# Gate columns of a second mixer: seven block products instead of eight, with added weight and token blocks

### Which function is being tuned?

```python
def second_block(x, ...):
    h = rms_norm(x, norm1_g[l])
    z = h @ w_in[l]                       # (512 x 1024) @ (1024 x 4608)
    u_pool, u_lru, u_gate = z[..., :o1], z[..., o1:o2], z[..., o2:o3]
    g_a = jax.nn.sigmoid(z[..., o3:o4])   # 1024 columns
    g_b = jax.nn.sigmoid(z[..., o4:])     # 1024 columns
    y_a = pooling_mixer(u_pool, ...) @ proj_a[l]
    y_b = rglru_mixer(u_lru, u_gate, ...) @ proj_b[l]
    x = x + (g_a * y_a + g_b * y_b) @ w_out[l]
    h2 = rms_norm(x, norm2_g[l])
    x = x + hier_moe_2(h2, ...)
    return rms_norm(x, norm_f_g)
```

### Which lines change?

For each gate chunk q (0 to 3) the weights are seen as 2 x 2 blocks: output half a (two tiles of 128 columns, p = 0 and 1) by width half b (512 channels). The tokens are seen as 2 x 2 blocks of width half by token half (256). One product of two blocks is eight matmuls of 128 x 128 on 128 x 256. Seven such products with added blocks on one or both sides take the place of the eight plain ones. The sums of weight blocks (eight instructions a chunk) and of token blocks (four in all) are made on GpSimd; ScalarE copies the first product out of PSUM and VectorE adds the other six to it, seven instructions a chunk; ScalarE then applies the sigmoid, twice a chunk, to 128 x 1024 in SBUF. The four pooling products now stand before and within chunks 1 and 2.

```diff
-POOL_AFTER = [26, 28, 30, 32]
+GATE0 = IN20 + 5
+def quarters(ap):
+    k = ap.shape[1] // 2
+    return {(a, b): ap[:, a * k:(a + 1) * k, b * HALF // 2:(b + 1) * HALF // 2] for a in range(2) for b in range(2)}
...
+    half_t = [slice(0, HALF // 2), slice(HALF // 2, HALF)]
+    b_of = quarters(m.a_t)
+    quarter = lambda ap: ap.rearrange("p (k n) -> p k n", k=4)
+    t_of = {1: quarter(x.rows_buf), 2: quarter(x.h_buf), 3: b_of[0, 1], 4: quarter(m.gate2)}
...
+    def block_of(q, a, b, p):
+        return weights_of(q)[:, 4 * b:4 * b + 4, (2 * a + p) * P:(2 * a + p + 1) * P]
...
+        def part(bank, left, right):
+            for p in range(2):
+                for k in range(4):
+                    last = pe.matmul(pz[:, bank, half_t[p]], left(p)[:, k, :], right[:, k, :], start=(k == 0), stop=(k == 3))
+            return last
+
+        def gate_block(q):
+            s1, s2, s4 = (at.__getitem__ for at in s_at[q])
+            w11, w12, w21, w22 = (lambda p, a=a, b=b: block_of(q, a, b, p) for a in range(2) for b in range(2))
+            m.stream.wait(pe, GATE0 + q)
+            if q:
+                added_up(pe, q - 1, "c12")
+            else:
+                copied_out(pe, 16)
+            part(0, w11, b_of[0, 0]).then_inc(mm, 1)
+            if q:
+                added_up(pe, q - 1, "u3")
+            else:
+                copied_out(pe, 17)
+            part(1, w12, b_of[1, 0]).then_inc(mm, 1)
+            if q:
+                added_up(pe, q - 1, "c22")
+            else:
+                copied_out(pe, 18)
+            weights_added(pe, q, "s1", 1)
+            tokens_added(pe, 1)
+            part(2, s1, t_of[1]).then_inc(mm, 1)
+            if q:
+                added_up(pe, q - 1, "c21")
+            else:
+                copied_out(pe, 19)
+            weights_added(pe, q, "s2", 1)
+            tokens_added(pe, 2)
+            part(3, s2, t_of[2]).then_inc(mm, 1)
+            if q in (1, 2):
+                pooled(2 * q - 1)
+            moved_out(pe, q, "p1")
+            weights_added(pe, q, "s4", 1)
+            part(0, s4, b_of[1, 1]).then_inc(mm, 1)
+            added_up(pe, q, "c11")
+            weights_added(pe, q, "s3", 1)
+            tokens_added(pe, 4)
+            part(1, w21, t_of[3]).then_inc(mm, 1)
+            added_up(pe, q, "u2")
+            m.stream.free(part(3, w22, t_of[4]), GATE0 + q)
...
-        for n in range(N):
+        for n in range(20):
...
+        for q in range(4):
+            if q in (1, 2):
+                pooled(2 * q - 2)
+            gate_block(q)
...
-        for n in range(20, N):
-            product_of(act, n)
-            act.activation(s.merge_gate[n - 20], pz[:, n % 4, :], ACT.Sigmoid).then_inc(ev_a, 1)
...
+        for q in range(4):
+            if q in (1, 2):
+                pooled(2 * q - 2)
+            top, low = rows_at[2 * q], rows_at[2 * q + 1]
+            multiplied(act, q, "p1")
+            act.activation(top[:, :, half_t[1]], both_p(0), ACT.Copy).then_inc(ev_a, 1)
+            if q in (1, 2):
+                pooled(2 * q - 1)
+            added_up(act, q, "c12")
+            act.activation(top, top, ACT.Sigmoid).then_inc(ev_a, 1)
+            added_up(act, q, "c21")
+            act.activation(low, low, ACT.Sigmoid).then_inc(ev_a, 1)
...
+        def gate_sums(q):
+            w21 = lambda p: block_of(q, 1, 0, p)
+            s1, s2, s4 = s_at[q]
+            m.stream.wait(pool, GATE0 + q)
+            for p in range(2):
+                pool.tensor_tensor(s1[p], w21(p), block_of(q, 1, 1, p), ALU.add).then_inc(sums_r, 1)
+            for p in range(2):
+                weights_added(pool, q, "s1", p)
+                pool.tensor_tensor(s2[p], s1[p], block_of(q, 0, 0, p), ALU.subtract).then_inc(sums_r, 1)
+            for p in range(2):
+                weights_added(pool, q, "s2", p)
+                pool.tensor_tensor(s4[p], block_of(q, 0, 1, p), s2[p], ALU.subtract).then_inc(sums_r, 1)
+            for p in range(2):
+                pool.tensor_tensor(w21(p), block_of(q, 0, 0, p), w21(p), ALU.subtract).then_inc(sums_r, 1)
+
+        pool.wait_ge(ev, 8)
+        pool.tensor_tensor(t_of[1], b_of[0, 1], b_of[0, 0], ALU.subtract).then_inc(token_sums_r, 1)
+        tokens_added(pool, 1)
+        pool.tensor_tensor(t_of[2], b_of[1, 1], t_of[1], ALU.subtract).then_inc(token_sums_r, 1)
+        tokens_added(pool, 2)
+        pool.tensor_tensor(t_of[4], b_of[1, 0], t_of[2], ALU.subtract).then_inc(token_sums_r, 1)
+        pool.wait_ge(fin, NT)
+        gate_sums(0)
         for g in range(4):
+            if g == 2:
+                tokens_added(pool, 3)
+                m.stream.wait_used(pool, GATE0 - 1)
+                pool.tensor_tensor(t_of[3], b_of[1, 1], b_of[0, 1], ALU.subtract).then_inc(token_sums_r, 1)
+                pool.wait_ge(xdone, 8)
+                gate_sums(1)
             copied_out(pool, 16 + g)
...
+        m.stream.wait_used(pool, GATE0)
+        gate_sums(2)
+        pool.wait_ge(pmm, 2)
+        gate_sums(3)
...
+        for q in range(4):
+            (c11, c12), (c21, c22) = ([rows[:, :, h] for h in half_t] for rows in rows_at[2 * q:2 * q + 2])
+            moved_out(dve, q, "p1")
+            multiplied(dve, q, "p2")
+            tt(c11, c12, both_p(1), ALU.add).then_inc(ev_v, 1)
+            multiplied(dve, q, "p6")
+            tt(c21, c12, both_p(3), ALU.add).then_inc(ev_v, 1)
+            multiplied(dve, q, "p5")
+            added_up(dve, q, "u2")
+            tt(c12, c21, both_p(2), ALU.add).then_inc(ev_v, 1)
+            multiplied(dve, q, "p3")
+            added_up(dve, q, "u4")
+            tt(c12, c12, both_p(0), ALU.add).then_inc(ev_v, 1)
+            multiplied(dve, q, "p7")
+            tt(c21, c21, both_p(1), ALU.add).then_inc(ev_v, 1)
+            added_up(dve, q, "u3")
+            tt(c22, c21, both_p(2), ALU.add).then_inc(ev_v, 1)
+            multiplied(dve, q, "p4")
+            added_up(dve, q, "c22")
+            tt(c21, c21, both_p(3), ALU.add).then_inc(ev_v, 1)
```

More of the change, by code:

```diff
@@ L1688, in mix_and_route @@
     x.hs, x.h, x.ht = a[1][:, 256:512], a[1][:, 512:768], a[1][:, 768:1024].rearrange("p (k n) -> p k n", k=2)
-    x.rows_buf = a[0]
+    x.rows_buf, x.h_buf = a[0], a[1]
     key, pick, hit = sb("key", [NE, NE]), sb("pick", [NE, NE]), sb("hit", [NE, NE])
@@ L2780, in copied_out, with multiplied, added_up, moved_out @@
             eng.wait_ge(ev_a if n % 2 else ev_v, n // 2 + 1)
-        elif n < 20:
+        else:
             eng.wait_ge(ev_v, n - 7)
-        else:
-            eng.wait_ge(ev_a, n - 11)
+    MM0, EV_V0, EV_A0, SUMS0, TOKEN_SUMS0 = 15, 12, 8, 1, 4
+    sums_r, token_sums_r = zeroed, cnt_r
+    def multiplied(eng, q, what):
+        if what == "p4":
+            m.stream.wait_used(eng, GATE0 + q)
+        else:
+            eng.wait_ge(mm, MM0 + 6 * q + ("p1", "p2", "p5", "p6", "p3", "p7").index(what) + 1)
+    def added_up(eng, q, what):
+        eng.wait_ge(ev_v, EV_V0 + 7 * q + ("c11", "u2", "u4", "c12", "u3", "c22", "c21").index(what) + 1)
+    def moved_out(eng, q, what):
+        eng.wait_ge(ev_a, EV_A0 + 3 * q + ("p1", "top", "low").index(what) + 1)
+    def weights_added(eng, q, what, p):
+        eng.wait_ge(sums_r, SUMS0 + 8 * q + 2 * ("s1", "s2", "s4", "s3").index(what) + p + 1)
+    def tokens_added(eng, n):
+        eng.wait_ge(token_sums_r, TOKEN_SUMS0 + n)
+    half_t = [slice(0, HALF // 2), slice(HALF // 2, HALF)]
+    b_of = quarters(m.a_t)
+    quarter = lambda ap: ap.rearrange("p (k n) -> p k n", k=4)
+    t_of = {1: quarter(x.rows_buf), 2: quarter(x.h_buf), 3: b_of[0, 1], 4: quarter(m.gate2)}
+    par_at = m.par[:, c.scratch:c.scratch + D]
+    two = lambda ap: [quarter(ap[:, 0:HALF]), quarter(ap[:, HALF:D])]
+    heads_at = m.big[:, 12288:13312]
+    s_at = [[two(par_at), [quarter(s.pool_y[:, n, :]) for n in (0, 1)], [quarter(s.pool_y[:, n, :]) for n in (2, 3)]],
+            [two(m.mods[:, n * D:(n + 1) * D]) for n in range(3)],
+            [two(par_at), two(heads_at), two(m.mods[:, 3 * D:4 * D])],
+            [two(m.mods[:, 4 * D:5 * D]), two(m.mods[:, 5 * D:6 * D]), [quarter(s.pool[:, n, :]) for n in (0, 1)]]]
+    both_p = lambda bank: pz[:, bank, :].rearrange("p (b t) -> p b t", b=2)
+    rows_at = [s.gate[:, 2 * n:2 * n + 2, :] for n in range(4)] +               [m.mods[:, 2 * n * T:(2 * n + 2) * T].rearrange("p (b t) -> p b t", b=2) for n in range(3)] +               [heads_at.rearrange("p (b t) -> p b t", b=2)]
+    def weights_of(q):
+        return m.ring[:, (GATE0 + q) % RING, :].rearrange("p (k n) -> p k n", k=KD)
+    def block_of(q, a, b, p):
+        return weights_of(q)[:, 4 * b:4 * b + 4, (2 * a + p) * P:(2 * a + p + 1) * P]
     def early(sp):
@@ L2837, in gates_of, with pooled @@
             last.then_inc(gmm, 1)
+        def pooled(g):
+            pe.wait_ge(pin, g + 1)
+            if g == 0:
+                pe.wait_ge(aa, 16)
+            if g >= 2:
+                pe.wait_ge(pev, g - 1)
```

(15 more changed lines are left out.)

### What did one profiled run look like?

How to read it: one execution, slowest core, us unless ns; L and a number is a source line. 1 busy time by engine, 2 the same in 40 slices (tenths; PEclk the granted TensorE clock), 3 DMA queues, 4 the chain that set the end, 5 groups by cost and what they waited for, 6 DMA issues and landing times. The chain is left out here.

```text
span 1400.8 us, 19408 instructions
## 1 busy us (share of the span) xinstructions
PE 1322.7 (94%) x7876; PEld 627.2 (45%) x7876; DVE 575.9 (41%) x1236; ACT 332.1 (24%) x574; POOL 117.5 (8%) x276
## 2 busy tenths in 40 slices
PE   4999999999998996798999999999999999999997
PEld 2555536864455332233564444444444543433332
DVE  7849545535664331121758971000223542111006
ACT  5522432433111110010445651110001111111113
POOL 4100000001000110010300024000000000110000
PEclk9999999999999998899999999999999999999999
DMA  9811111064737899999641112212027388999994
GB/s 372 345 61 61 61 60 62 4 244 184 316 138 283 344 422 426 422 425 419 284 180 60 60 60 68 112 60 75 0 91 328 113 312 333 421 391 419 394 420 191
DMA packets 40938, 316.00 MB, mean 226 GB/s; under 512 B 6910, under 2 KB 6918, under 8 KB 20880
## 3 DMA queue, kind: packets, MB, share of 16 engines
q1 hardware_dynamic: 32808, 296.34, 52.7%
q0 software_dynamic: 7584, 17.33, 3.2%
q10 hardware_dynamic: 456, 1.08, 0.2%
HBM read 302.11 MB, written 22.56 MB: 232 GB/s over the span
## 5 line engine op out<-in xcount | busy, mean ns | idle before, releaser
L2821 PE MATMUL mix_ps<-y_t,store 128*128 128x512 f32 (+1 forms) x640 | 249.7, 550 | 1.4 <-ACT y_t L2902 1.4
L2821 PEld LDWEIGHTS mix_ps<-y_t,store 128*128 128x128 f32 x640 | 121.7, 190 | 126.9 <-issue 123.8
L2207 PE MATMUL m_ps<-store,par 128*32 128x512 f32 (+2 forms) x896 | 148.6, 594 | 0.0
L2207 PE MATMUL mix_ps<-store,par 128*32 128x512 f32 (+2 forms) x688 | 120.2, 619 | 24.0 <-DMA store<-in_gu 13.9
L1124 PE MATMUL mix_ps<-y_t,store 128*128 128x512 f32 x320 | 142.7, 599 | 0.0
L1124 PEld LDWEIGHTS mix_ps<-y_t,store 128*128 128x128 f32 x320 | 59.3, 190 | 71.5 <-issue 70.5
L2207 PEld LDWEIGHTS m_ps<-store,par 128*32 128x32 f32 (+2 forms) x896 | 46.1, 119 | 81.1 <-issue 81.1
L3139 DVE TENSOR_TENSOR store<-store,m_ps 128x512 f32<-128x512 f32 x8 | 5.5, 689 | 183.5 <-PE m_ps L3123 183.5
L2349 DVE TENSOR_TENSOR m2r_a<-m2r_a,m_ps 128x256 f32<-128x256 f32 x22 | 9.3, 421 | 170.8 <-ACT m2r_a L2270 170.8
L2207 PEld LDWEIGHTS mix_ps<-store,par 128*32 128x32 f32 (+2 forms) x688 | 36.3, 122 | 91.2 <-issue 91.2
L2229 PE MATMUL m_ps<-store,m2r_a 128*32 128x512 f32 (+2 forms) x448 | 76.3, 595 | 0.6 <-ACT m2r_a L2274 0.6
(11 more groups left out here) (735 smaller groups left out, 1839.3 us busy)
## 6 DMA issues: line engine op xcount, KB each, us to landing
store<-in_gu SPq DMA_DIRECT2D x54, 2048.0 KB, 15.5
store<-in_dn SPq DMA_DIRECT2D x54, 1024.0 KB, 17.2
store<-in_w_in SPq DMA_DIRECT2D x14, 2048.0 KB, 10.7
store<-in_w_ada SPq DMA_DIRECT2D x12, 2048.0 KB, 9.6
mods<-in_gu SPq DMA_DIRECT2D x10, 2048.0 KB, 13.4
mods<-in_dn SPq DMA_DIRECT2D x10, 1024.0 KB
store<-in_w_out SPq DMA_DIRECT2D x4, 2048.0 KB, 8.5
store<-y_rows SPq DMA_DIRECT2D x8, 1024.0 KB, 9.9
```

The costliest lines, as they stand in the source:

```text
L2207: last = pe.matmul(ps[who, 2 + j % 2, :], xt[:, k, who], w[:, k, :], start=(k == 0), stop=(k == KD - 1))
L2821: last = pe.matmul(pz[:, n % 4, cols], w[:, k, j * P:(j + 1) * P], m.a_t[:, k, cols], start=(k == 0), stop=(k == KD - 1))
```

### How fast was the old version?

| | before |
|---|---|
| median of 3 runs | 1405.25 us (1403.08 to 1405.41) |
| the profiled execution's own time | 1402.55 us |
| its span | 1400.8 us |
| mean granted TensorE clock | 0.985 of full speed |
| PE (TensorE matmul) busy | 1322.7 us, 94% of the span |
| PEld (weight load, overlaps PE) busy | 627.2 us, 45% |
| DVE (VectorE) busy | 575.9 us, 41% |
| ACT (ScalarE) busy | 332.1 us, 24% |
| POOL (GpSimd) busy | 117.5 us, 8% |
| HBM read and written | 302.11 MB and 22.56 MB |

### Did it help?

Change in run time: -0.98%.

| | before | after |
|---|---|---|
| median | 1404.16 us (1401.5 to 1405.41, 4 runs) | 1389.15 us (1386.01 to 1392.3, 4 runs) |
| ratio of the times, 95% interval | 1 | 0.9902 (0.9877 to 0.9927) |
| span of the profiled execution | 1400.8 us | 1387.6 us |

The kernel became faster by 1.0%, which is 13.8 us of 1404.16 by the ratio (10.3 to 17.3 us by the interval); the two medians differ by 15.0 us.

The account below looks back on a forecast made before the run. TensorE, busy all the time at the full granted clock, was taken to bound the gate stage. Saving 12.9 us there and giving back 0.5 made -12.4 us, hence 1392.8 us, range 1389.8 to 1396.5.

Parts of the forecast that it names:

- The price of the products: Gate stage on TensorE: 448 records of 256 columns take about 97.0 us instead of 109.9, giving up 12.9 us.
- The sums hidden behind TensorE: Gate stage on GpSimd: eight sums a chunk take 10.1 us against 24.3 us of TensorE, so TensorE should not wait.
- The times at which TensorE asks for the sums: Gate chunks 1 to 3: sums needed from 877, near 908 and 934 us, ready near 859, 886 and 896.
- What is given back at the end: End of gate stage: the last addition and last sigmoid, now over 128 x 1024, give back about 0.5 us.
- The strongest way to be slower: GpSimd sums on strided blocks at 3.8 us, eight taking 30 us: about 1414 us; chance of slower 0.03.
- The total: Whole kernel: -12.9 + 0.5 = -12.4 us, giving 1392.8 us, range 1389.8 to 1396.5; chance of faster 0.94.

### Why was the prediction right?

The main cause: the sixteen gate tiles need one eighth fewer columns on TensorE, and TensorE was the only thing that limited the stage. With one of the seven products of every chunk of weights made twice, so that TensorE has eight again, and all else of the change kept, the kernel took 1403.73 us, 1.0004 of the kernel before (0.9991 to 1.0018), and the trace was longer by 13.8 us between the mixer's first product and the end of the gate tiles. The changed kernel without the added product takes 1389.15 us, 0.9902 of before.

**The price of the products: right.** The prediction took 28 products of 16 records at about 0.216 us, 97.0 us, in place of 109.9, a saving of 12.9. They took 0.2157 us each, 96.7 us, and the stage with what leads to it became 13.17 us shorter. A record of 256 columns costs just over half of one of 512 (0.4293 us), and the weight load of 0.19 us that goes with each is still shorter than the record. The kernel before, with its gate tiles made in halves of 256 columns and nothing else changed, showed the same 0.2158 us a record, and 0.63 us more in all. TensorE's queue loads the next weights while a matmul runs, says the Trainium skill in "TensorE: Matmul & The Clock Gate" (section "Step-by-step: what each phase is for", the step on LDWEIGHTS); the trace agrees, with PEld busy for 82.84 us of the 95.80 and no gap on PE.

**The sums hidden behind TensorE: right for the gate stage.** The prediction gave a chunk 10.1 us on GpSimd and had the sums of chunks 1, 2 and 3 ready near 859, 886 and 896 us. They took 9.8 us and were ready at 857.1, 883.4 and 894.2. No block product waited. With nine pairs of sums a chunk in place of four, some 50 us more on GpSimd in all, the stage and what leads to it grew by only 3.75 us. The times at which TensorE asks for the sums were read too late: the prediction had 877, 908 and 934 us, but two chunks on from 877, at its own 24.3 us a chunk and with the pooling products between, come to about 903 and 928. In the trace they were 876.3, 902.2 and 927.3. The sums were still ready 18.8 us and more ahead, so the error cost nothing.

**What it left out.** It counted the sums against TensorE's need alone, and not against VectorE. Chunk 0's sums run while VectorE works for the recurrent mixer. There they took 12.6 us instead of 9.8, and VectorE's products of two SBUF tensors between 1.47 and 1.75 us instead of 0.69. Four such instructions and a scan put VectorE behind by about 4.6 us in the changed kernel. It cost nothing: the way from the mixer's first product to the first gate product takes 154.1 us in the changed kernel, and 154.0 in the kernel before (267.39 less sixteen tiles of 6.87 and four pooling products of 0.86). By the order of the work it is the four PSUM banks that take such a delay up, since TensorE needs a bank again only three tiles later; no run tested this by itself. With every sum made three times the reserve was used up: TensorE waited twice on the way, and 8.1 us were lost there, 5.9 of them in these waits and 2.2 at the lower clock that followed. The Trainium skill says in "SBUF — State Buffer" (section "Who interferes with whom") that VectorE and GpSimd hold a shared pair of ports exclusively: VectorE takes it with two SBUF inputs, against a GpSimd instruction that reads SBUF, or in a mode that uses both ports for one input. The traces agree on who is held up: VectorE's products of two SBUF tensors were, and a step with one SBUF tensor and a scalar went from 0.55 to 1.54 us, while additions with one SBUF and one PSUM input stayed at 0.69 us beside running sums, and the reciprocal at 3.35 us.

**What is given back at the end: the mechanism was right, the size was not.** The prediction put 0.5 us for the last addition and the longer sigmoid; it was 0.98 us. In the kernel before, the clock-keeping matmul ended last (at 960.04), behind the last sigmoid (959.83), and the next phase began 1.49 us later. After the change the chain of addition and sigmoid ends last, 1.99 us after the start of that matmul where it was 1.02, and the next phase again begins 1.50 us later. Splitting the last sigmoid in two took back 0.43 us of it in the trace; the kernel then took 1390.05 us, no difference from 1389.15 that the times can show. The longer wait there, 2.47 us of TensorE in place of 1.48, has a second risk that the prediction did not name. In the trace of the changed kernel the next phase's first product ran at the full clock, 3.67 us. But in three variants that waited 2.04 to 2.47 us at this place (the eighth product given back, nine pairs of sums, the sigmoid split) it was granted 0.67 to 0.69 of the clock and took 5.31 to 5.37 us. Whether the changed kernel loses these 1.6 to 1.7 us in some of its runs is open.

**The strongest way to be slower.** The prediction named sums on GpSimd of three times the price, and about 1414 us, 8.8 us more than before. With every sum made three times the kernel took 1420.66 us, 1.0145 of before, and the traces are 20.4 us apart (290.34 against 269.90 from the mixer's first product to the next phase). The mechanism is real, and its price was set too low: the forecast left out TensorE's waits ahead of the stage, while VectorE works beside GpSimd (5.9 us), and the lower granted clock after four of the waits (5.3 us in the stage and 2.2 ahead of it). The sums in the changed kernel cost 1.25 us each, so the case was not met.

**The total.** The prediction said 1392.8 us, 1389.8 to 1396.5, starting from 1405.25 us for the kernel before. The ratio of 0.9902 on that start is 1391.5 us, inside the range; the median of 1389.15 us itself lies 0.65 us under it. By the two traces the change itself is worth 13.17 - 0.98 = 12.19 us, where 12.4 were forecast. The measured times differ by 13.8 us by their ratio, with 10.3 to 17.3 us as the interval, so they agree with it. In the traces 1.34 us more lie ahead of the mixer. That they do not belong to the change was not tested by a run of its own, but the traces of unchanged code scatter by more: the mixer's first product began at 691.63 us in one trace of that code and at 687.03 in another.

### What carries over to other kernels?

Where the trace shows TensorE busy without a gap and other engines idle beside it, seven block products for eight give back their columns nearly in full: here 13.2 of the 13.7 us that an eighth of 109.9 makes, with a weight load (0.19 us) still shorter than a record of the halved width (0.216 us). Check two things for the sums on GpSimd: when TensorE asks for them, and which instructions of VectorE that read from SBUF run beside them, as both engines slow each other. Look at what ends last before a change of phase, since a chain of addition and activation behind the last product falls there in the open. Count TensorE's clock into every wait that a change may bring: after some of them the next product took 1.6 to 1.8 us longer, on top of the wait itself.

### What did the runs show of the hardware?

- VectorE and GpSimd together: a VectorE product of two SBUF tensors (128 x 512) went from 0.69 to between 1.47 and 1.78 us beside sums of 128 x 512, a convolution step (128 x 511) from 0.75 to 1.64, a scan from 1.22 to 2.17, a step with one SBUF tensor and a scalar from 0.55 to 1.54, and a GpSimd sum from 1.25 to as much as 1.9 us on average of a pair (3.85 us for two). Additions from PSUM and reciprocals did not change.
- Sums on GpSimd over blocks of a weight slot (four pieces of 128 elements a partition) cost 1.25 us, no more than 1.26 us for 512 elements in one piece.
- After waits of TensorE of 3.23, 4.08 and 4.08 us, the next product of 16 records was granted 0.67 to 0.68 of the full clock and took 5.2 us instead of 3.45; after one of 3.32 us it kept the full clock. After 4.61 us a product of four records ran at 0.50 and took 3.75 us instead of 1.88. At the change of phase, waits of 2.04 to 2.47 us were followed by 0.67 to 0.69 in three traces and by the full clock in two. So the length of the wait alone does not tell.
- The next phase's first matmul came 1.49 to 1.51 us after the last engine's end, whichever engine that was.
